# Nine modulation units of mixer 2: their sums of products move from TensorE to VectorE

**Profile.** The page is one execution under the profiler, slowest core; times in us unless marked ns, Lnnn a source line. Parts: engine busy times, 40 slices in busy tenths (PEclk is TensorE's granted clock), DMA queues, the critical chain, the costliest instruction groups (busy, mean ns, idle before and its releaser), DMA issues.

```text
span 2514.9 us, 50072 instructions
## 1 busy us (share of the span) xinstructions
PE 2474.3 (98%) x19574; PEld 2265.1 (90%) x19574; DVE 1443.4 (57%) x2436; ACT 1130.6 (45%) x1351; POOL 1232.6 (49%) x502
## 2 busy tenths in 40 slices
PE   7999999999999999999999999999999999999998
PEld 5797997899999999998887977899999999998886
DVE  2537666266767777776665553255766756443333
ACT  2253324444444444454445444344544444445444
POOL 2574445775344444444443666465444444444443
PEclk9999999999999999999999999999999999999999
DMA  9974555596787777777776665377666565556553
GB/s 390 392 271 182 202 226 215 214 382 246 272 289 261 266 282 268 264 260 280 284 258 240 217 259 203 134 297 273 219 232 226 217 252 186 178 185 200 190 189 131
DMA packets 140525, 611.66 MB, mean 243 GB/s; under 512 B 15600, under 2 KB 15984, under 8 KB 115824
## 3 DMA queue, kind: packets, MB, share of 16 engines
q1 hardware_dynamic: 140112, 609.09, 66.7%
q10 hardware_dynamic: 288, 0.79, 0.1%
HBM read 607.72 MB, written 2.10 MB: 242 GB/s over the span
## 4 chain that ended last, share of the span: by engine, by line
issue 68%; POOL 30%; POOLq 1%; DMA 1%; ACT 0%
POOL wlo L1801 30%; DMA raw<-wstream 1%; POOLq L1798 1%; POOLq L1800 0%; POOLq L394 0%; ACT whi L1817 0%; POOL xT L1808 0%; POOLq L1801 0%; ACT hi_h L1817 0%; POOLq L2978 0%
## 5 line engine op out<-in xcount | busy, mean ns | idle before, releaser
L1801 POOL TENSOR_TENSOR wlo<-raw,whi 128x1024 fp32r<-128x1024 f32 x496 | 1228.8, 2484 | 1260.2 <-ACT whi L1817 1259.4
L1817 ACT ACTIVATE whi<-raw 128x1024 fp32r<-128x1024 f32 x760 | 800.8, 1059 | 942.3 <-PE psum L2044 710.1
L2044 PE MATMUL psum<-hi_h,whi 128*128 128x256 f32 x4224 | 1207.3, 286 | 5.7 <-DVE lo_h L2468 4.3
L2044 PE MATMUL psum<-hi_h,wlo 128*128 128x256 f32 x4224 | 1190.5, 282 | 0.0
L2044 PE MATMUL psum<-lo_h,whi 128*128 128x256 f32 x4224 | 1190.0, 282 | 0.0
L2044 PEld LDWEIGHTS psum<-hi_h,whi 128*128 128x128 f32 x4224 | 798.7, 189 | 21.4 <-issue 9.4
L2044 PEld LDWEIGHTS psum<-hi_h,wlo 128*128 128x128 f32 x4224 | 799.0, 189 | 1.8 <-issue 1.4
L2044 PEld LDWEIGHTS psum<-lo_h,whi 128*128 128x128 f32 x4224 | 798.6, 189 | 0.0
L2468 DVE TENSOR_TENSOR wlo<-raw,whi 128x1024 fp32r<-128x1024 f32 x264 | 387.4, 1471 | 278.2 <-ACT whi L1817 278.2
L2476 DVE SCALAR_TENSOR_TENSOR psum<-ada_raw,cact,psum 128x256 f32<-128x256 f32 x814 | 342.3, 482 | 23.4 <-DMA ada_raw<-adastream 20.0
L2044 PE MATMUL psum<-whi,gshi 128*128 128x512 f32 x704 | 276.4, 393 | 0.3 <-DVE wlo L2468 0.3
(11 more groups left out here) (176 smaller groups left out, 1603.4 us busy)
## 6 DMA issues: line engine op xcount, KB each, us to landing
raw<-wstream SPq DMA_DIRECT2D x760, 512.0 KB, 4.7
ada_raw<-adastream SPq DMA_DIRECT2D x168, 1024.0 KB, 6.8
arena<-adastream SPq DMA_DIRECT2D x24, 1024.0 KB, 18.1
xT<-x_in SPq DMA_DIRECT2D x8, 512.0 KB, 7.2
gs_pages<-tabs_in SPq DMA_DIRECT2D x2, 512.0 KB, 4.2
gs_pages<-rw_in SPq DMA_DIRECT2D x2, 512.0 KB, 7.1
y_out<-xT SPq DMA_DIRECT2D x2, 512.0 KB, 3.2
y_out<-xT ACTq DMA_DIRECT2D x1, 512.0 KB, 2.8
```

Of the source, the lines that this page charges most:

```text
L1801: nc.gpsimd.tensor_tensor(wlo[:, q, :], raw[:, q, :], whi[:, q, :].bitcast(F32), ALU.subtract).then_inc(sem.lo_ready, 1)
L1817: return nc.scalar.activation(out_, in_, ACT.Copy, scale=scale)
L2044: return nc.tensor.matmul(o, lhsT, rhs, start=start, stop=stop, skip_group_check=True)
```

**Timings so far.**

| | before |
|---|---|
| time, median of 3 runs | 2517.72 us (2514.91 to 2518.43) |
| the profiled execution | 2516.65 us |
| its span | 2514.9 us |
| mean granted clock of TensorE | 0.995 |
| PE, busy | 2474.3 us, 98% |
| VectorE, busy | 1443.4 us, 57% |
| ScalarE, busy | 1130.6 us, 45% |
| GpSimd, busy | 1232.6 us, 49% |

**Task.**

```python
def second_block(x, c, w_ada, b_ada, norm1_w, w_in, b_gates, mlstm_norm_w, w_out,
              norm2_w, w_up, w_conv, b_conv, w_down, norm_f_w):
    mod = jax.nn.silu(c) @ w_ada + b_ada
    shift1, scale1, gate1, shift2, scale2, gate2 = jnp.split(mod, N_MOD, axis=-1)
    ...
        h = modulate(rms_norm_2(x, norm1_w), shift1, scale1)
        p = h @ w_in
        ...
        y_f = fourier_mix(u_f)
        y_m = mlstm_bidirectional(q_in, k_in, v_in, gates, mlstm_norm_w) * o_gate
        mix = jnp.concatenate([y_f, y_m], axis=-1)
        x = x + gate1[:, None, :] * (mix @ w_out)
        h2 = modulate(rms_norm_2(x, norm2_w), shift2, scale2)
```

**Change tried.** Units 72 to 80 are made by VectorE. `mix_products(n, k0, k1)` makes the products k0 to k1 of unit 72 + n, each added onto the one before in PSUM; the calls stand at points of VectorE's own work, most of them between two steps of a head. The first product of a unit waits until TensorE has finished the unit before. TensorE only does `finish_rows` for each unit, at nine new places. The row matmuls, the copies of rows and one memset go. The loads of the units are issued at a list of slabs of their own, and the second half's load waits for the products of the unit before instead of for TensorE's rows.

```diff
@@ -83,12 +83,12 @@
...
 SPOTS1 = (32, 36, 40, 44, 48, 52, 56, 60, 64, 68, 72, 76, 80, 84, 88, 92, 104)
-SPOTS2 = (12, 16, 20, 24, 32, 40, 48, 56, 64)
+UNIT_SLABS2 = ((6, 7), (16, 17), (19, 20), (31, 33), (36, 38), (44, 45), (47, 49), (52, 53), (55, 57))
 OUT_UNITS = 7
...
 LOOP_UNITS = (START_UNITS + 3, START_UNITS + 11)
-MIX_UNITS2 = (72, 72 + len(SPOTS2))
+MIX_UNITS2 = (72, 72 + len(UNIT_SLABS2))

@@ -131,7 +131,7 @@
...
 def by_pe(u):
-    return u < LOOP_UNITS[0] or LOOP_UNITS[1] <= u < MIX_UNITS1[1] or MIX_UNITS2[0] <= u < MIX_UNITS2[1]
+    return u < LOOP_UNITS[0] or LOOP_UNITS[1] <= u < MIX_UNITS1[1]

@@ -1252,7 +1252,7 @@
...

-        def pe_mix2(pe, st, mm, product, part, spot):
+        def pe_mix2(pe, st, mm, product, part, finish_rows):
             def slot(g, s):
@@ -1264,8 +1264,12 @@
...
                 st["slabs"] = GS * g + 2 * s + 2
-                if st["slabs"] in SPOTS2:
-                    spot()
+                finish_at({16: 1})
+
+            def finish_at(places):
+
+                if st["slabs"] in places:
+                    finish_rows(MIX_UNITS2[0] + places[st["slabs"]])

@@ -1278,7 +1282,8 @@
...
                         st["free"][g % 2] = (sem.kept, 10 + g)
-                        spot()
+                    if k % 2:
+                        finish_at({28: 2, 39: 4, 43: 5, 58: 8})

@@ -1358,6 +1363,7 @@
...
             ins.then_inc(sem.gates, 1)
+            finish_rows(MIX_UNITS2[0])
             slot(1, 1)
@@ -1376,6 +1382,8 @@
...
                 head_scores(h)
+                if h == 1:
+                    finish_rows(MIX_UNITS2[0] + 3)
                 advance(4)
@@ -1385,11 +1393,13 @@
...
             fourier_tokens(0)
+            finish_rows(MIX_UNITS2[0] + 6)
             advance(2)
...
             head_scores(3)
+            finish_rows(MIX_UNITS2[0] + 7)
             advance(5)
@@ -1514,7 +1523,7 @@
...

-        def dve_mix2(dve, at, st, tt, ts, stt, unit_rows, scaled):
+        def dve_mix2(dve, at, st, tt, ts, stt, mix_products, scaled):
             V = nc.vector
@@ -1528,7 +1537,7 @@
...
             tt(gate_columns(1), wg_in4, gate_columns(0).bitcast(F32), ALU.subtract).then_inc(*at.up(sem.wg_ready))
-            unit_rows()
+            mix_products(0, 0, 16)
             one, zero = page(21)[BOTH, 512:768], page(21)[FWD, 768:1024]
@@ -1537,9 +1546,10 @@
...
             stt(f_abs, f_min, 2.0, gate_in[FORGET], ALU.mult, ALU.subtract).then_inc(*at.up(sem.f_abs))
+            mix_products(1, 0, 11)
             dve.wait_ge(sem.f_ln, 2)
             tt(f_min, f_min, f_abs, ALU.subtract).then_inc(*at.up(sem.gt_ready))
-            unit_rows()
+            mix_products(1, 11, 16)

@@ -1564,10 +1574,9 @@
...
                                bank[5][:, 0:P].rearrange("p (b d x) -> p b d x", b=2, d=2)[:, :, :, 0:4]).then_inc(*at.up(sem.rows_out))
-            unit_rows()
             for k in range(4):
                 scaled("norm_final", sem.x_ready, rstd1[:], k)
-            unit_rows()
+            mix_products(2, 0, 11)

@@ -1626,18 +1635,20 @@
...
                 head(h, 0)
+                mix_products(*((2, 11, 16), (4, 0, 5), (5, 11, 16))[h])
                 head(h, 1)
-                unit_rows()
+                mix_products(*((3, 0, 11), (4, 5, 16), (6, 0, 12))[h])
                 head(h, 3)
-            unit_rows()
+                mix_products(*((3, 11, 16), (5, 0, 11), (6, 12, 16))[h])
+            mix_products(7, 0, 16)
             head(3, 0)
+            mix_products(8, 0, 8)
             head(3, 1)
+            mix_products(8, 8, 16)
             head(3, 3)
-            unit_rows()
             dve.wait_ge(*at.last)
...
             mixed_lo(0)
-            unit_rows()
             gated(1)
@@ -1673,9 +1684,8 @@
...

-            def mixer(n0, n1, first, units, spots):
-
-                at = ada_places(first, units, spots)
+            def mixer(n0, n1, at):
+
                 for n in range(n0, n1):
@@ -1753,7 +1763,7 @@
...
             sp.dma_start(page(22), rw_in[:, 1, :]).then_inc(sem.tables1_landed, 16)
-            mixer(3 * GS, B1_OUT, 0, MIX_UNITS1, SPOTS1)
+            mixer(3 * GS, B1_OUT, ada_places(0, MIX_UNITS1, SPOTS1))
             at_out = out_places(B1_OUT, MIX_UNITS1[1])
@@ -1774,7 +1784,8 @@
...
             sp.dma_start(small[:], wg_in).then_inc(sem.tables2_landed, 16)
-            mixer(B2 + RING, B2_OUT, B2, MIX_UNITS2, SPOTS2)
+            mixer(B2 + RING, B2_OUT, {B2 + n: [(MIX_UNITS2[0] + k, s)] for k, at in enumerate(UNIT_SLABS2)
+                                          for s, n in enumerate(at)})
             out_slabs(B2_OUT, B2_UP, out_places(B2_OUT, MIX_UNITS2[1]))
@@ -2451,8 +2462,8 @@
...
             st["free"] = {0: (sem.x_ready, 8), 1: (sem.norm_dve, STEPS[2] + 5)}
-            st.update(unit=MIX_UNITS2[0], units=MIX_UNITS2, spots=SPOTS2, slabs=0, after_taken={MIX_UNITS2[0]: 10})
-            pe_mix2(pe, st, mm, product, part, spot)
+            st.update(slabs=0)
+            pe_mix2(pe, st, mm, product, part, finish_rows)
             output(B2_OUT, MIX2, 4, 12, (sem.mix_split, 4, 2))
@@ -2537,11 +2548,11 @@
...

-            def unit():
+            def unit(follows=True):

...
                 st["unit"] += 1
-                if not by_pe(u - 1):
+                if follows:
                     modulation(u - 1)
@@ -2574,6 +2585,23 @@
...
                     st["spot"] = u + 2
+
+            def mix_products(n, k0, k1):
+
+                u = MIX_UNITS2[0] + n
+                for kt in range(k0, k1):
+                    s, k = divmod(kt, 8)
+                    if k == 0:
+                        dve.wait_ge(sem.ada_landed[s], 16 * (u - START_UNITS + 1))
+                    w, c = ada_raw[:, s, k * 256:(k + 1) * 256], cact[:, 16 + kt:17 + kt]
+                    if kt == 0:
+                        dve.wait_ge(sem.ada_sum, u)
+                        ts(sums_of(0), w, c, None, ALU.mult).then_inc(*at.up(sem.step))
+                    else:
+                        dve.wait_ge(*st["sum"])
+                        stt(acc[:, 0, 0, :] if kt == KT - 1 else sums_of(0), w, c, sums_of(0), ALU.mult, ALU.add
+                            ).then_inc(*at.up(sem.ada_used if kt == 7 else sem.acc_ready if kt == KT - 1 else sem.step))
+                    st["sum"] = at.last

@@ -2846,7 +2874,7 @@
...
                     for k in range(2 if g < 3 else 1):
-                        unit()
+                        unit(g + k > 0)
                     if g == 3:
@@ -2875,9 +2903,8 @@
...
             u = st["unit"] - 1
-            V.memset(bank[7][:, 0:256], 0.0).then_inc(*at.up(sem.step))
             tt(modc[:, 2 * u:2 * u + 2], ffn_sums, col("bada", 2 * u, 2), ALU.add).then_inc(*at.up(sem.sums_taken))
-            dve_mix2(dve, at, st, tt, ts, stt, unit_rows, scaled)
+            dve_mix2(dve, at, st, tt, ts, stt, mix_products, scaled)
             output(B2_OUT, MIX2, 4, MIX_UNITS2, 96 + 32, "norm2", B2_UP)
```

**Estimate beforehand.** The prediction took TensorE, busy for 98% of the span, to bound the kernel. From 2517.7 us it subtracted 16.6 for the nine units' row matmuls and added 2 for new waits, giving 2503 us, range 2499 to 2510.

**After the run.** The edit hardly moved the run time (-0.17%).

The changed kernel takes 2512.47 us (median of 19 runs, 2510.33 to 2515.77) against 2516.08 us (2514.42 to 2520.62) for the kernel before on the same chip: 3.6 us less, a ratio of 0.9983 with a 95% interval of 0.9977 to 0.9990. That is a gain of 0.17%. The forecast was 2503 us, with 2499 to 2510 as its range, some 14.6 us less than before. The two profiled executions took 2516.65 and 2511.51 us, 5.1 us apart.

A forecast was written before the change was run, and what follows sets the result against it.

The forecast's parts named there:

- TensorE bounds mixer 2 and nine units are worth 16.6 us: Mixer 2: TensorE hardly idles, so removing nine units' row matmuls, each holding its queue 1.84 us, saves 16.6 us.
- 1 to 3 us of new TensorE waits would be all: Mixer 2: products on VectorE, cut to the head chains' waits, cost TensorE 1 to 3 us of new waits.
- the products could collide with the head chains: Head chains, before the next scores: eleven products in a wait shrunk to about 4 us make VectorE some 1.5 us late.
- the weight stream would not suffer: Weight stream: costs nothing, since loads of units that waited for TensorE now wait for products finished earlier.
- The strongest other side named: Mixer 2: late unit loads stall VectorE inside head chains, TensorE waits over 2 us a unit, 2520 us; slower: 0.05.

**Why the prediction was wrong.**

**The main cause.** The gain was forecast at 14.6 us and came out at 3.6 us. The change freed what it was meant to free, but four of the nine units stood on TensorE ahead of the first head of mixer 2. There VectorE has a chain of its own, 33.4 us before and 37.3 us after without idle time (scan of the gate rows, running maximum, 16 scalings of x by the final norm's gain), and the first scores wait for its end. TensorE arrived 8.4 us too early, and after that idle time its clock was at half for some 9 us of work, which cost about 4.1 us by the trace. The sum is -16.6 + 8.4 + 4.1 = -4.1 us; the medians say -3.6 us, the two profiled executions -5.1 us. With the scalings moved behind the last head, and the first scores no longer waiting for them, the kernel took 2499.78 us against 2512.47 us for the change alone and 2516.9 us before. The same move without the change left the kernel before at 2516.52 us.

**That TensorE bounds mixer 2 and nine units are worth 16.6 us: right.** Each unit held the matmuls behind it back by 1.84 us. With the new wait removed, the kernel came out 17.1 us under the one before, and 16.7 us under the one before with its scalings moved the same way (2499.78 against 2516.52).

**That 1 to 3 us of new TensorE waits would be all: the step that failed.** The forecast allowed 2 us for the products inside the waits of the head chains and looked no further. It had the two numbers it lacked in the trace of the kernel before: VectorE ended the last scaling at 1464.15 us and the first scores began at 1466.91 us. This left 2.8 us in hand, against 7.4 us of row matmuls (four units of 1.84 us) about to go from TensorE ahead of that point. The trace even showed a wait for this chain, and the forecast read over it. It took TensorE's matmuls in mixer 2 to follow no idle time but 1.1 us ahead of one group. The same view, TensorE's groups of instructions from 1380 to 1760 us, has this row too:

```profile
L2044 PE MATMUL psum<-tabs,acc 128*128 128x1 f32 x64 | 8.6, 239 | 1.8 <-DVE acc L2468 1.3 <-DVE acc L2492 0.5
```

The last 0.5 us of it are TensorE waiting at 1464.5 us for a copy that VectorE makes right behind the 16 scalings. The row matmuls ahead had covered the rest of the chain. With them gone TensorE came 9.0 us earlier, and it waited 8.4 us. Not all of this could be read beforehand: 2.0 us are VectorE ending later than before, since its small operations on the gate rows took 4 us more (why is taken up at the end).

**That the products could collide with the head chains: harmless.** The forecast placed VectorE about 1.5 us late where eleven products stand in one shortened wait, and took 1 to 3 us of waits from such places. In the changed kernel VectorE does go from those products straight into the third head with no idle time, but TensorE does not wait for it. With 108 of the 144 products left out the kernel took 2511.85 us and TensorE still waited 8.4 us, so VectorE's added load had no part in the loss that these runs could show.

**That the weight stream would not suffer: right.** In the changed kernel no wait of TensorE from 1380 to 1760 us but the one of 8.4 us is over 0.8 us, and with the scalings moved no wait of TensorE in mixer 2 and the output projection is over 0.8 us.

**The strongest other side named was the wrong one.** Late loads of the units were to stop VectorE, cost TensorE over 2 us a unit and give 2520 us. In the changed kernel VectorE's waits from 1395 to 1655 us hold none for a load of the nine units.

**The clock was left out of the sum.** The forecast put it at nothing and gave no reason. The granted clock was 0.50 from 1464 to 1472 us, behind 8.4 us in which TensorE did nothing, and matmuls that took 1.13 and 1.99 us before took 2.04 and 3.78 us. With the wait filled by matmuls that nothing reads the clock stayed at 1.00 and the kernel took 2510.42 us. The Trainium skill, page "TensorE: Matmul & The Clock Gate", section "Part 1: The HAM clock gate (the "warmup" mystery)", states that the array runs at 1.2 GHz after idle time and at 2.4 GHz once busy; this trace agrees, with 0.50 and 1.00.

**What to carry to other kernels.**

When work is taken off the bounding engine, list every point ahead of which it is taken off where that engine joins another, and hold the time removed up to there against what the other engine has in hand (here 7.4 us against 2.8 us). A chain of the other engine that the profile shows without idle time and ending just ahead of a join is the next limit, even if only a small wait shows for it (0.5 us here), and it can end later than before (2.0 us here). First move out of it whatever the join does not need. A wait that opens on TensorE may be paid twice, since the matmuls behind it can run at half clock (8.4 us, then 4.1 us).

**What the runs showed of the hardware that was not expected.**

VectorE's small operations with SBUF inputs took up to six times as long in some places. One of 32x256 took 0.41 us before the change and 2.50 us after it, with the same operands, and the chain from the scan to the last scaling grew by 4 us (33.4 to 37.3 us) with none of the products in it. Two places make up this growth: the operation just named, and a pair of 32x256 that took 0.86 us before and 2.96 us after. The 16 scalings took 14.8 us (997 ns each) ahead of the first head, and 8.5 us (604 ns each) where they were moved to. GpSimd's timeline of the changed kernel, in the first place:

```profile
1445.55 2.50 POOL L1812 TENSOR_TENSOR wlo<-raw,whi 128x1024 fp32r<-128x1024 f32 x1 [1.14 <-ACT whi L1828]
```

The 2.50 us operation of VectorE at 1445.82 began behind GpSimd's at 1445.55 and ended after it. Before the change the same operation of VectorE began at 1445.41, ahead of GpSimd's, and took 0.41 us; the next one, at 1445.86, took 2.54 us:

```profile
1445.72 2.40 POOL L1801 TENSOR_TENSOR wlo<-raw,whi 128x1024 fp32r<-128x1024 f32 x1 [1.29 <-ACT whi L1817]
```

Where the scalings were moved to, GpSimd made only two splits beside them, and the second took 4.49 us, longer than the 2.4 us usual here (VectorE's and GpSimd's timelines of that kernel):

```profile
1592.57 8.50 DVE L2485 SCALAR_TENSOR_TENSOR xT<-xT,cols,rstd 128x256 f32<-128x256 f32 x16
```

```profile
1598.79 4.49 POOL L1810 TENSOR_TENSOR wlo<-raw,whi 128x1024 fp32r<-128x1024 f32 x1 [3.94 <-ACT whi L1826]
```

The Trainium skill, page "SBUF — State Buffer", section "SBUF: two separate sides", states that an operation of VectorE with two SBUF inputs and one of GpSimd that reads SBUF take a shared pair of ports for their whole length: the one that starts first has it, and the other waits. The times agree with it, and so do the products, which read their second input from PSUM and kept to 484 ns; no run here took GpSimd's work away, and the cause is not shown.
